# First block's branch gates: high weights meet high and low tokens in one 512-column matmul, and VectorE adds the two halves

## The edit

In the gate chunks the two matmuls that use the high weights become one: the same stationary operand meets the high tokens and the low tokens as one moving operand of 2 x 256 columns, and the results land in the two halves of the bank. The low weights still meet the high tokens in a matmul of 256 columns that adds into the lower half. So a gate chunk is 8 matmuls of 512 and 8 of 256 columns. For this, `h_hi` and `h_lo` become the two halves of one buffer `h_both`.

ACT evicts the upper half (high weights by low tokens) into `gates`. DVE then adds the lower half, read from PSUM, to it in place, one instruction of 128 x 256 for each gate chunk, at the end of its turn of c, behind a wait for ACT's eviction. It signals `gate_out`, 32 times per layer. PE waits for `gate_out` of chunk c - 2 where it waited for `out` of c - 2, from chunk 23 on. ACT waits for the last `gate_out` before the sigmoids.

```diff
+    both_banks = lambda c: ps[:, c % 2, :].rearrange("p (n t) -> p n t", t=T)
...
     def on_pe(pe, after):
         def unit(c):
             pe.wait_ge(s["lo"], s.at("lo", c + 1))
-            if c >= 2:
+            if c - 2 > ZC:
+                pe.wait_ge(s["gate_out"], s.at("gate_out", c - 2 - ZC))
+            elif c >= 2:
                 pe.wait_ge(s["out"], s.at("out", c - 1))
             for k in range(KD):
...
                 w = slice(k * P, (k + 1) * P)
+                if c > ZC:
+                    nc.tensor.matmul(both_banks(c), B.w_hi[:, c % SPLIT, w], B.h_both[:, :, k, :], start=(k == 0), stop=False,
+                                     skip_group_check=True)
+                    mm = nc.tensor.matmul(bank(c), B.w_lo[:, c % SPLIT, w], B.h_hi[:, k, :], start=False, stop=(k == KD - 1),
+                                          skip_group_check=True)
+                    continue
                 mm = product(nc, bank(c), B.w_hi[:, c % SPLIT, w], B.w_lo[:, c % SPLIT, w], B.h_hi[:, k, :], B.h_lo[:, k, :],
                              k == 0, k == KD - 1)
...
             if c > ZC:
-                dst, src = B.gates[:, c - ZC - 1, :], bank(c)
+                dst, src = B.gates[:, c - ZC - 1, :], ps[:, c % 2, T:2 * T]
...
         nc.scalar.copy(B.b_fox.rearrange("p c t -> p (c t)"), ps[:, 5, :]).then_inc(s["fox_ready"], 1)
+        act.wait_ge(s["gate_out"], s.at("gate_out", GC))
         for k in range(KD):
...
             if j is not None and 1 <= j < n_units + 1:
                 att.dve_recip(dve, ch, j - 1)
+            if c > ZC:
+                dve.wait_ge(s["out"], s.at("out", c + 1))
+                g = B.gates[:, c - ZC - 1, :]
+                nc.vector.tensor_tensor(g, g, bank(c), ALU.add).then_inc(s["gate_out"], 1)
...
-        B.h_hi, B.h_lo = alloc(nc, ctx, B, F32R, h_hi=(P, KD, T), h_lo=(P, KD, T))
+        (B.h_both,) = alloc(nc, ctx, B, F32R, h_both=(P, 2, KD, T))
+        B.h_hi, B.h_lo = B.h_both[:, 0], B.h_both[:, 1]
```

More of the change, by code:

```diff
@@ L1448, in mixer_stage @@
                  upper_first=lambda act, c: upper_unit(act, c), lower_first=lambda dve, c: lower_unit(dve, c))
-MIXER_ROWS = "w0 w1 w2 w3 hi lo mm out "
+MIXER_ROWS = "w0 w1 w2 w3 hi lo mm out gate_out "
 MIXER_SEMS = (NORM + Attention.SEMS + MIXER_ROWS + "x_scaled0 x_scaled1 " "qk_sq qk_ms qk_var qk_std qk_rstd qk_spread v_turned v_copied sig chain "
@@ L1462 @@
                     turned=MIXER_UNITS, probs_t_ready=MIXER_UNITS, out_ready=MIXER_UNITS, out_copied=MIXER_UNITS,
-                    **{f"w{n}": 16 * len(range(n, N_MIX, RAW)) for n in range(RAW)}, hi=N_IN + KD, lo=N_IN + KD, mm=N_IN + KD - 2, out=N_IN,
+                    **{f"w{n}": 16 * len(range(n, N_MIX, RAW)) for n in range(RAW)}, hi=N_IN + KD, lo=N_IN + KD, mm=N_IN + KD - 2, out=N_IN, gate_out=GC,
                     x_scaled0=1, x_scaled1=2, qk_sq=2, v_copied=1, chain=CHAINED, q_ready=2, acc_done=2 * TC, x_done=2 * TC,
```

## The program it belongs to

```python
h = _rmsnorm(x, mix_norm[l])
z = h @ w_in[l]
(c_a, c_b, s_b, s_c, s_x, a_q, a_k, a_v,
 f_q, f_k, f_v, f_f, z_gate) = jnp.split(z, SPLITS, axis=-1)
...
g = jax.nn.sigmoid(z_gate).reshape(bsz, t, N_BRANCH, D_MODEL)
merged = (g[:, :, 0] * p_conf + g[:, :, 1] * p_sc
          + g[:, :, 2] * p_swa + g[:, :, 3] * p_fox)
x = x + merged @ w_out[l]
```

## Baseline

| | |
|---|---|
| median of 3 runs | 2577.21 us (2575.39 to 2577.81) |
| the profiled execution's own time | 2574.28 us |
| its span, first to last instruction | 2572.4 us |
| mean granted TensorE clock | 0.993 of full |
| gate chunks, layer 1 | about 280 to 399 us |
| gate chunks, layer 2 | about 898 to 1018 us |
| first expert weights asked for (second block) | 1580.22 us |

### Its profile

How to read it: one execution, slowest core, us unless ns; L and a number is a source line. 1 busy time by engine, 2 the same in 40 slices (tenths; PEclk the granted TensorE clock), 3 DMA queues, 4 the chain that set the end, 5 groups by cost and what they waited for, 6 DMA issues and landing times. The chain is left out here.

```text
span 2572.4 us, 33023 instructions
## 1 busy us (share of the span) xinstructions
PE 2470.8 (96%) x12861; PEld 1647.5 (64%) x12862; DVE 1219.2 (47%) x2008; ACT 862.2 (34%) x1429; POOL 29.3 (1%) x59
## 2 busy tenths in 40 slices
PE   8999999999999999999899999999999999999997
PEld 6789998888888999888777886333333333333332
DVE  6557747755755764775554557222212221222123
ACT  5345545544444455544434443001000100001001
POOL 0000000000000000000000000000000000000000
PEclk9999999999999999999999999999999999999999
DMA  9664445775764443675431237999999999999975
GB/s 357 239 213 134 144 134 184 260 252 172 258 212 151 157 148 122 236 262 195 148 112 58 83 122 265 421 428 428 428 429 428 429 429 429 429 428 428 428 333 210
DMA packets 113644, 689.42 MB, mean 268 GB/s; under 512 B 20705, under 2 KB 22145, under 8 KB 87841
## 3 DMA queue, kind: packets, MB, share of 16 engines
q1 hardware_dynamic: 105840, 656.47, 65.9%
q0 software_dynamic: 7696, 31.49, 3.5%
q10 hardware_dynamic: 2, 0.01, 0.0%
HBM read 685.79 MB, written 2.12 MB: 267 GB/s over the span
## 5 line engine op out<-in xcount | busy, mean ns | idle before, releaser
L2597 PE MATMUL ps<-wexp_all_second,con_all_whole 128*64 128x512 f32 x3168 | 704.6, 595 | 29.0 <-DMA wexp_all_second<-in_w_lin 28.6
L2597 PEld LDWEIGHTS ps<-wexp_all_second,con_all_whole 128*64 128x64 f32 x3168 | 220.2, 137 | 468.7 <-issue 395.4
L300 PE MATMUL ps<-h_hi_first,w_hi_first 128*128 128x256 f32 x848 | 247.5, 292 | 1.0 <-DVE h_lo_first L255 1.0
L300 PE MATMUL ps<-hi_gu_first,h_hi_first 128*128 128x512 f32 x616 | 245.5, 399 | 1.2 <-DVE lo_gu_first L410 1.2
L301 PE MATMUL ps<-lo_gu_first,h_hi_first 128*128 128x512 f32 x616 | 240.7, 391 | 0.0
L302 PE MATMUL ps<-hi_gu_first,h_lo_first 128*128 128x512 f32 x616 | 240.6, 391 | 0.0
L302 PE MATMUL ps<-h_hi_first,w_lo_first 128*128 128x256 f32 x848 | 240.4, 284 | 0.0
L301 PE MATMUL ps<-h_lo_first,w_hi_first 128*128 128x256 f32 x848 | 240.3, 283 | 0.0
L410 DVE TENSOR_TENSOR lo_gu_first<-raw_gu_first,hi_gu_first 128x1024 fp32r<-128x1024 f32 x182 | 212.6, 1220 | 29.3 <-ACT hi_gu_first L405 29.3
L978 DVE TENSOR_TENSOR w_lo_first<-raw_first,w_hi_first 128x1024 fp32r<-128x1024 f32 x122 | 148.9, 1222 | 129.5 <-ACT w_hi_first L971 128.1
L405 ACT CAST hi_gu_first<-raw_gu_first 128x1024 fp32r<-128x1024 f32 x182 | 179.3, 1052 | 7.8 <-DMA raw_gu_first<-in_ffn_wgu 7.8
(11 more groups left out here) (489 smaller groups left out, 3901.2 us busy)
## 6 DMA issues: line engine op xcount, KB each, us to landing
wexp_all_second<-in_w_gate SPq DMA_DIRECT2D x64, 2048.0 KB, 23.0
wexp_all_second<-in_w_lin SPq DMA_DIRECT2D x64, 2048.0 KB, 25.6
wexp_all_second<-in_w_down SPq DMA_DIRECT2D x64, 2048.0 KB, 20.5
raw_gu_first<-in_ffn_wgu SPq DMA_DIRECT2D x154, 512.0 KB, 5.1
raw_first<-in_w_mix SPq DMA_DIRECT2D x138, 512.0 KB, 3.4
raw_d_first<-in_ffn_wd SPq DMA_DIRECT2D x60, 512.0 KB, 5.6
raw_second<-in_w_mix SPq DMA_DIRECT2D x57, 512.0 KB, 3.3
wada_first<-in_w_ada POOLq DMA_DIRECT2D x48, 512.0 KB, 5.4
```

The source lines that it names most:

```text
L300: nc.tensor.matmul(out, w_hi, x_hi, start=start, stop=False, skip_group_check=True)
L2597: mm = nc.tensor.matmul(dst[side(half), :], lhs(k), B.wexp[2 * "gld".index(kind) + part][:, k % 4, half * HALF:(half + 1) * HALF], start=( ...
```

## On the chip

Change in run time: +0.18%.

After: median 2580.53 us over 22 runs (2577.83 to 2588.8), beside 2576.3 us (2571.5 to 2581.0) over 22 runs of before. The ratio is 1.0018, interval 1.0012 to 1.0025, so +4.6 us (+3.1 to +6.4). The forecast was 2577.7 us, +0.5. The time lies in the range and, by its middle, inside the 0.2% line, but it is a loss, and nine times the small one that was forecast. The profiled execution has a span of 2579.1 us where before had 2572.4.

A forecast was written before the change was run, and what follows sets the result against it. PE was taken to set the gate chunks' pace, narrowly. Per layer 3.4 us saved against about 3.7 of waits gave +0.3; both layers, taken as +0.5 on the 2577.21 median, made 2577.7 us, range 2572 to 2582 for 8 in 10.

The forecast's parts named there:

- The delay by DVE's turn: Chunks 23 to 36: PE waits for the bank until DVE's turn and addition end; chunk 36 2.0 us late per layer.
- PE's idle time: Before chunks 23, 26, 29, 30 and 34, ended by DVE's addition: 1 to 2 us each, 5 to 6 per layer.
- The addition: DVE, each gate chunk: 0.34 us of queue (bounds 0.28 and 0.45), 11 us per layer against 46 of idle time.
- The saving: PE's gate-chunk matmuls: merging saves 0.0133 us per step, 0.107 per chunk, 3.4 per layer, 6.8 in both layers.
- 17 x 0.107 = 1.8: Chunks 36 to 52, ACT waiting for PE: PE regains 0.107 us in each, 1.8 us per layer.
- a wait of 0.1: Chunk 52: PE may wait 0.1 us for the addition of chunk 50, which stands behind DVE's layer norm.
- A layer gains 3.4 us of matmul time and loses about 3.7 in waits: Sum over a layer's gate chunks: savings and waits nearly cancel, +0.3 us per layer.
- rival one: Gate chunks: DVE's turn is not in PE's way, the whole 6.8 us remain, 2570.4 us; chance 0.10.
- no transfer is moved or added: Transfers: the change leaves them as they are; SP's waits come at most 2 us later, covered by three raw buffers.
- rival three: PE's matmuls: merging saves nothing; 2.0 to 2.8 us lost per layer, 2581.2 to 2582.7 us; chance 0.14.
- Rival two: From chunk 36 on: additions lengthen the loop of ACT and DVE, 7.4 us per layer, 2592 us; chance 0.08.
- second price: Matmul spacing by the Trainium skill's distance: waits stay, 0.6 us saved per layer, +1.7 per layer, 2580.6 us.

The follow-up runs named there:

- add_only: The changed kernel with three matmuls of 256 columns per step as before, keeping the additions and their waits; ratio 1.0014 against before.
- third_bank: The changed kernel with a free PSUM bank as third bank in chunks 21 to 32, PE waiting for chunk c - 3; ratio 1.0003 against before.
- no_add: The changed kernel without additions, PE waiting for ACT's copy, the product of high weights and low tokens left out; ratio 0.9985 against before.

## Looking back

### Why the prediction was right or wrong

- **The delay by DVE's turn was right in sum and place, its sign in the profile was not.** Forecast starts of chunks 23, 26, 29, 30, 34 and 36 were 287.2, 297.65, 309.3, 313.2, 327.75 and 336.7; measured 287.10, 297.28, 308.91, 312.93, 327.37 and 336.34. After's chunk 21 begins 0.38 us earlier than before's, so counted from there the six are 1.6, 1.7, 1.7, 2.2, 2.0 and 2.0 us late, where 1.3, 1.7, 1.7, 2.1, 2.0 and 2.0 were forecast. Six additions of 0.34 us in DVE's queue were to delay chunk 36 by 2.0; it is 2.06, and add_only, which has the additions alone, shows 2.04. Only this total is measured, not which six. But PE's idle time was to be 1 to 2 us at each of five chunks, 5 to 6 in all: it is 0.27 to 1.60 at four, none at chunk 34, and 3.3 with chunk 52's, since a delay that PE has once taken over is not waited for again. That the remedy is not another bank is shown by third_bank.
- **The addition** was right: 0.34 us of queue; eviction, end of the gates and sigmoids in the forecast order.
- **The saving was mis-sized.** Forecast 0.107 us per chunk, 0.0133 per step, from the earlier trace rows. From the eviction of chunk 36 to that of 51 before takes 57.90 us and after 56.59: fifteen chunks regain 1.3, where 15 x 0.107 = 1.6 were forecast, so 0.087 per chunk and 0.011 per step. A pair of a 512- and a 256-column matmul takes 0.349 us and not 0.3467, in two paces. Here are the first and the eighth 512-column matmul of chunk 21 (2.47 us for seven steps) and of chunk 50 (2.42 us):

```profile
279.27 0.40 PE L1009 MATMUL ps<-h_both_first,w_hi_first 128*128 128x512 f32 x1
...
281.74 0.40 PE L1009 MATMUL ps<-h_both_first,w_hi_first 128*128 128x512 f32 x1
...
389.88 0.39 PE L1009 MATMUL ps<-h_both_first,w_hi_first 128*128 128x512 f32 x1
...
392.30 0.39 PE L1009 MATMUL ps<-h_both_first,w_hi_first 128*128 128x512 f32 x1
```

- **Two more chunks were counted that give nothing.** The 17 x 0.107 = 1.8 holds chunks 36 and 52 too. Chunk 36 saves nothing: ACT evicts it 3.15 us after its start in both kernels. For chunk 52 a saving of 0.1 and a wait of 0.1 were to cancel; its eviction comes 3.63 us after that of 51 instead of 3.32, 0.3 lost to the addition of chunk 50 behind the layer norm. In sum 2.06 - 1.31 + 0.3 is 1.05 per layer, where 2.0 - 1.8 + 0.1 = 0.3 was forecast, and 2.1 in all instead of 0.5.
- **A wrong way of telling it.** "A layer gains 3.4 us of matmul time and loses about 3.7 in waits" came out at a nearly right sum, but the 3.4 were not there to gain: no_add, without any addition, gains 1.4, all of it from chunk 36 on. The first half's matmuls never counted. By the same run rival one's 2570.4 us could not have been reached.
- **A term that was missing.** The forecast had "no transfer is moved or added" and counted nothing behind the gate chunks. The FFN's first transfer lands 1.16 us later per layer in the mean of the profiles, 2.3 us in both, about half of the loss. Its cause stays open.
- **The range held, the middle did not.** The time lies in 2572 to 2582 because that range was drawn over most of rival three. The forecast's middle is 4.1 us off: 1.5 in the gate chunks and some 2 outside them, all in the slow direction. That the time fell inside all the same is in part luck, since no term of the forecast stood for the transfer.
- **The rivals.** Rival two did not come: ACT still waits 37.4 us for PE and nothing piles up from chunk 36 on. Rival three's outcome, 2.0 per layer, is that of add_only (2.2), but not of the change, since PE does save. Its second price, +1.7 per layer, counts the 17 chunks from 36 on, while the 0.6 us saved beside it counts all 32. The Trainium skill, "TensorE: Matmul & The Clock Gate", section "Back-to-back issue gap", gives N / 2.4 + 2.5 ns for a single matmul on its own, and says itself that a stream of matmuls with weight loads comes at another distance. By the formula the saving would be 2.5 ns a step; by after's evictions it is 11, so the trace does not agree.

### What to carry to other kernels

Before counting a saving on the busiest engine, look stage by stage whether two other engines wait for each other in turns: PE was busy for 98% of the first half, and 15 chunks of shorter matmuls saved nothing there. An instruction added to a queue of such a loop costs its queue time wherever that engine has no idle time to take it, here 2.0 us for fifteen additions of 0.34, whatever buffer it frees. So such an exchange belongs only where the engine that gets the work has a lead, here from chunk 36 on. And where timings scatter by 0.2%, measure a stage between two events that both traces have: it told 0.1 us, and it told where a difference of 2 us did not lie. Look behind the changed stage too: half of this loss lies there.

### What was unexpected of the hardware

- Pairs of a 512- and a 256-column matmul come at two paces, 0.347 and 0.353 us, with a mean of 0.349. The separate rows would make 0.3467. It is the same with the operand in one piece.
- Stretches of some 3 us at half the clock stand at the same few places of the program in the fourteen traces, but each execution has only some of them. They make most of the scatter: 1.9 us per 0.001 of mean clock.
- One transfer of 512 KB took 4.6 to 6.0 us from issue to its use in three kernels and 6.1 to 7.4 in eleven, without any change of the transfers.
